# First four token tiles as one group in the projection stage of a hybrid attention layer

## Chip, core and metric

One NeuronCore of a Trainium2 chip runs the whole program. The metric is the device time of one execution in microseconds (us), as the median of several runs.

## What is computed

One layer on 1024 latent and 256 prompt tokens, width 1024. For this case only its front matters: RMSNorm, shift and scale from a conditioning vector, and the projection of the result to keys and values.

```python
def _modulation(cvec, w_ada, b_ada):
    m = jax.nn.silu(cvec) @ w_ada + b_ada
    return m[..., :D_MODEL], m[..., D_MODEL:2 * D_MODEL], m[..., 2 * D_MODEL:]

def _project(x, shift, scale, w_in):
    h = _rmsnorm(x) * (1.0 + scale) + shift
    p = h @ w_in
```

Behind it come a neighbourhood attention, a sliding-window attention, and the merge with an output projection and a final RMSNorm.

## The kernel before

The program has a front, two attention stages (`pairs`, called twice) and a merge (`finish`). Each engine has one instruction stream, written out by hand in program order, and the streams meet only by semaphores (`wait_ge`, `then_inc`). An engine that waits holds up all that stands behind it in its stream. The diff touches `front` alone.

`front` handles ten tiles of 128 tokens, each 1024 wide, in groups `XG` (line 135): tiles 0 and 1, tiles 2 and 3, tiles 4 to 7, and the two prompt tiles 8 and 9. A "chunk" (`CHUNK`, line 138) is one group and one of KD = 8 slices of 128 columns. For a group, ACT and DVE square the tiles with a running sum (`square`, `square_too`), ACT takes the root (`root`), and DVE normalises (`normalise`, lines 629 to 637). For a chunk, PE transposes (`transposed`, line 394) into one of two buffers in PSUM, ACT applies shift and scale (`modulate`, line 538), and DVE splits the result in a high and a low part (`parts`, line 670), since every product of fp32 numbers is taken as three matmuls of parts (high x high, high x low, low x high).

Shift and scale come from the modulation: eight "slabs" of 1 MB of weights (`load_slab`), and for each k, `modulation(k)` on PE, `mod_rows(k)` on ACT, `columns(k)` on PE, `modf_of(k)` on DVE. The loop over k at line 461 interleaves modulation(k + 1), the value matmuls of the first half (`first_values`, 320 of 640 columns) for tiles 0 to 3, columns(k + 1) and the next transposes. After the loop PE takes the keys of tiles 0 to 3 (`keys_chunk(0, k)`, lines 471 and 472) and then "value units" (`value_unit`, line 429): units 4 to 7 are the second value half of tiles 0 to 3, units 8 to 19 both halves of tiles 4 to 9. Before unit 4, the weights of the second half must have been split, by `values_high` on ACT and `values_low` on DVE, in three portions (`VK`). In ACT's stream these stand behind four squares and a root of tiles 4 to 7, in DVE's stream behind their normalisation (lines 595 to 601, 750 to 755):

```python
        for u in range(FIRST_TILES):
            value(u)
        normalise(2)
        for m in range(len(VK)):
            values_low(m)
```

SP issues all loads and stores of `front` in one stream (lines 300 to 359): first the conditioning vector and small constants, then tiles, slabs, the weights of values and keys, and later gate weights, cached values and the stores of v (`store_v`). A value unit's result goes through one of four PSUM accumulators and one of four store buffers (`vst`).

Of the kernel before, what the change touches and what calls it, by code (L numbers as in the profile page):

```python
# [43 lines left out]
P = 128  # L44
# [67 lines left out]
def front(nc, io, block, left, right, right_later, ident, scol, hm, hm_raw, wv, wkb, wt, wraw, craw, w_in, w_hi, w_lo, most):  # L112
# [4 lines left out]
    def sem(name):  # L117
# [8 lines left out]
    junk = left["junk"]  # L126
    sel = left["sel"]
# [26 lines left out]
    small_in, ident_in, const_set, table_in = (sem(n) for n in ("small_in", "ident_in", "const_set", "table_in"))  # L154
    x_in = [sem(f"x_in{g}") for g in range(NX)]
    x_in0b = sem("x_in0b")
# [16 lines left out]
    def narrow(i):  # L173

        return XG[CHUNK[i][0]][1] == 2 and CHUNK[i][0] < PROMPT_G

# [8 lines left out]
    def modulated(i):  # L185

        n = XG[CHUNK[i][0]][1] * P
        c0 = 256 * (i % 4) if narrow(i) else 512 * (i % 2)
        return h32[:, :, :].rearrange("p a b -> p (a b)")[:, c0:c0 + n]

    def modulated_after(i):

        if narrow(i):
            return max(i - 3, 0)
        return i - 1 if i >= 2 * KD + 2 else 2 * KD

    def x(g):

        return (x0[:, 0:2, :], x0[:, 2:4, :], x1, x2)[g]
# [37 lines left out]
    def _(sp):  # L237
        def load_x(g):

            t0, n = XG[g]  # L240
            sp.dma_start(x(g)[:, :, :], io["x"][t0 * P:(t0 + n) * P, :].rearrange("(t p) d -> p t d", p=P)
                         ).then_inc(x_in[g], 16)

        def load_first_x():

            for t, done in ((0, x_in[0]), (1, x_in0b)):
                sp.dma_start(x0[:, t, :], io["x"][t * P:(t + 1) * P, :]).then_inc(done, 16)
# [71 lines left out]
        load_x(2)  # L319
# [5 lines left out]
        load_x(3)  # L325
        sp.wait_ge(xn_done, XG[2][0])
# [48 lines left out]
    def _(pe):  # L375
# [28 lines left out]
        def first_values(g, k):  # L404

            t0, n = XG[g]
            pe.wait_ge(lo_done, CHUNK.index((g, k)) + 1)
            pe.wait_ge(wv_lo, k // 2 + 1)
            for t in range(t0, t0 + n):
                for i, (a, b) in enumerate(((0, 0), (0, 1), (1, 0))):  # L410
                    mm = pe.matmul(v_ps[:, t, 0:HW], hm[:, a, k, t * P:(t + 1) * P], wv[:, b, k, 0:HW],  # L411
                                   start=(k == 0 and i == 0), stop=(k == KD - 1 and i == 2))
                if k == KD - 1:
                    mm.then_inc(mm_done, 1)

        def keys_chunk(g, k):

            t0, n = GROUPS[g]
            pe.wait_ge(lo_done, (g + 1) * KD + k + 1 if g > 0 else 2 * KD)
            if g == 0:  # L420
                pe.wait_ge(wk_lo, k // 2 + 1)
                pe.wait_ge(mod_ready, 2 * KD)
            for i, (a, b) in enumerate(((0, 0), (0, 1), (1, 0))):
                mm = pe.matmul(k_ps[:, 0:n], wkb[:, a, k * P:(k + 1) * P], hm[:, b, k, t0:t0 + n],
                               start=(k == 0 and i == 0), stop=(k == KD - 1 and i == 2))
            if k == KD - 1:
                mm.then_inc(k_mm, 1)

        def value_unit(u):

            t, n = UNITS_V[u]
            pe.wait_ge(lo_done, KD * max([t0 <= t < t0 + tn for t0, tn in XG].index(True) + 1, 2))
# [41 lines left out]
        for j in range(3):  # L474
            transposed(2 * KD + 2 * j)
            transposed(2 * KD + 2 * j + 1)
            value_unit(5 + j)
        transposed(2 * KD + 6)
        transposed(2 * KD + 7)
        pe.wait_ge(k_raw, 1)  # L480
        for k in range(KD):
            keys_chunk(1, k)
        for j in range(4):
            value_unit(8 + j)
            transposed(3 * KD + 2 * j)
            transposed(3 * KD + 2 * j + 1)
# [14 lines left out]
    def _(act):  # L501
        def square(g, t):

            n = XG[g][0] + t
            if t == 0:
                act.wait_ge(x_in[g], 16)
            if n > 0 and g > 0:
                act.wait_ge(sq_done, n)
            act.activation(x1[:, t, :] if g == 0 else junk[:, :], x(g)[:, t, :], ACT.Square, accum_out=ss[:, n:n + 1]).then_inc(sq_done, 1)
# [67 lines left out]
        act.wait_ge(small_in, 48)  # L577
# [5 lines left out]
        square(0, 0)  # L583
        root(0)
        square(1, 0)
        root(1)
        for k in range(KD):
            mod_rows(k)
            if k % 2 == 0:
                first_values_high(k // 2)  # L590
            modulate(2 * k)
            modulate(2 * k + 1)
            if k % 2 == 0:
                keys_high(k // 2)
        for u in range(FIRST_TILES):
            value(u)
        for t in range(XG[2][1]):
            square(2, t)
        root(2)
        for m in range(len(VK)):  # L600
            values_high(m)
        keys(0)
        value(4)
        for j in range(3):
            modulate(2 * KD + 2 * j)
            modulate(2 * KD + 2 * j + 1)
            value(5 + j)
        modulate(2 * KD + 6)
        modulate(2 * KD + 7)
        for t in range(XG[3][1]):  # L610
            square(3, t)
        root(3)
        keys(1)
        for j in range(4):
            value(8 + j)
            modulate(3 * KD + 2 * j)
            modulate(3 * KD + 2 * j + 1)
# [10 lines left out]
    def _(dve):  # L628
        def normalise(g):
# [5 lines left out]
            for t in range(n):  # L635
                dve.tensor_scalar(x(g)[:, t, :], x(g)[:, t, :], rstd[:, t0 + t:t0 + t + 1], None, ALU.mult
                                  ).then_inc(xn_done, 1)

        def modf_of(k):

            dve.wait_ge(small_in, 48)
# [22 lines left out]
        def square_too(n, done):  # L664

            dve.wait_ge(done, 16)
            dve.tensor_tensor_reduce(x1[:, n, :], x0[:, n, :], x0[:, n, :], 1.0, 0.0, ALU.mult, ALU.add, ss[:, n:n + 1]
                                     ).then_inc(sq_done, 1)
# [69 lines left out]
        square_too(1, x_in0b)  # L738
        normalise(0)
        square_too(3, x_in[1])  # L740
        normalise(1)
        for k in range(KD):
            modf_of(k)
            if k % 2 == 0:
                first_values_low(k // 2)
            parts(2 * k)
            parts(2 * k + 1)
# [8 lines left out]
        for j in range(3):  # L756
            parts(2 * KD + 2 * j)
            parts(2 * KD + 2 * j + 1)
            if j == 0:
                keys(0)  # L760
            value(5 + j)
        parts(2 * KD + 6)
        parts(2 * KD + 7)
        normalise(3)
        for j in range(4):
            value(8 + j)
            parts(3 * KD + 2 * j)
            parts(3 * KD + 2 * j + 1)
# [1705 lines left out]
```

## Time and profile before

| | us |
|---|---|
| median of 3 runs | 1133.01 |
| lowest and highest of these | 1131.08, 1134.87 |
| the profiled execution | 1128.62 |
| its span, first to last instruction | 1126.7 |

The profile is of one execution. PE is the matmul engine, PEld its weight loads, DVE, ACT and POOL are the vector, scalar and GpSimd engines, SP issues transfers. Times in rows count from the start of the span. "[3.47 <-DVE x L636]" means that the engine was idle for 3.47 us before the instruction and that the end of that wait came from DVE's instruction of line 636 on x. Matmuls overlap: the length of a group of them reaches a little into the next.

### The profile page before, as it was taken

The numbers are of one execution on the slowest core, as the hardware profiler recorded it, in microseconds if no ns is written. First come the engines' busy times: TensorE is split into PE (matmuls) and PEld (weight loads), VectorE is DVE, ScalarE is ACT, GpSimd is POOL, SyncE is SP. The second block draws the span as 40 slices with busy tenths as digits, with TensorE's granted clock in tenths as the row PEclk, the third lists the DMA queues.
The fourth block names the chain that finished last, engine by engine and source line by source line (L and its number), as shares of the span: only waits on it lengthen the run. The fifth ranks groups of instructions, "written<-read, shape, count | busy, mean of one in ns | idle before, by whom it ended". The sixth has DMA issues, their size and how long they took to land.

```text
span 1126.7 us, 18453 instructions
## 1 busy us (share of the span) xinstructions
PE 1069.3 (95%) x6515; PEld 944.5 (84%) x6515; DVE 772.5 (69%) x1555; ACT 557.1 (49%) x1045; POOL 104.5 (9%) x115
## 2 busy tenths in 40 slices
PE   4989999999999999999899999999999789999997
PEld 2889988888988898888788888778888769898896
DVE  3578767867876786777688688678789666445443
ACT  3542336554663664476477477477477442121111
POOL 0000100000000000000000000000001244352430
PEclk9999999999999999999999999989999999999999
DMA  8823636883984698299489488569579975443630
GB/s 347 330 93 101 206 130 137 168 202 71 182 171 142 137 183 219 53 180 204 150 182 178 94 180 177 139 144 185 111 169 244 263 254 194 139 172 109 203 131 38
DMA packets 319136, 189.01 MB, mean 168 GB/s; under 512 B 256198, under 2 KB 299206, under 8 KB 318028
## 3 DMA queue, kind: packets, MB, share of 16 engines
q1 hardware_dynamic: 305228, 165.97, 60.7%
q10 hardware_dynamic: 13824, 21.96, 5.9%
q8 instruction: 48, 0.79, 0.3%
q14 instruction: 36, 0.29, 0.1%
HBM read 94.27 MB, written 32.78 MB: 113 GB/s over the span
## 4 chain that ended last, share of the span: by engine, by line
PE 62%; DVE 14%; DMA 9%; ACT 6%; SPq 5%; issue 4%; DVEq 0%; ACTq 0%
PE d_ps_pairs L108 15%; PE s_ps_pairs L108 10%; PE y_ps L2130 10%; PE b_ps L108 8%; PE o_ps_pairs L996 5%; DMA xl<-pl 5%; PE v_ps L108 4%; DVE pl L1689 3%; SPq L1120 3%; DVE mn L1612 3%; ACT pr L1375 2%; ACT ph L1395 2%; PE s_ps_pairs L1246 2%; DMA gt<-gates_d 2%; PE v_ps L411 1%
## 5 line engine op out<-in xcount | busy, mean ns | idle before, releaser
L108 PE MATMUL d_ps_pairs<-h,wt 128*128 128x384 f32 (+4 forms) x1848 | 354.8, 348 | 4.1 <-ACT craw L1413 3.4
L108 PEld LDWEIGHTS d_ps_pairs<-h,wt 128*128 128x128 f32 x1848 | 321.5, 190 | 27.0 <-ACT craw L1413 6.4
L108 PE MATMUL s_ps_pairs<-h,wt 128*128 128x512 f32 (+1 forms) x864 | 171.7, 356 | 0.7 <-DVE wt L1710 0.4
L1375 ACT ACTIVATE pr<-s_ps_pairs,mx 128x896 f32<-128x896 f32 (+1 forms) x128 | 124.8, 978 | 77.1 <-DVE mx L1634 76.8
L108 PEld LDWEIGHTS s_ps_pairs<-h,wt 128*128 128x128 f32 x864 | 141.6, 189 | 23.1 <-ACT pr L1375 0.7
L1689 DVE SCALAR_TENSOR_TENSOR pl<-pr,rden,ph 128x896 f16<-128x896 f32 (+1 forms) x128 | 140.1, 1116 | 28.2 <-DMA xl<-pl 20.3
L1395 ACT ACTIVATE ph<-pr,rden 128x896 f16<-128x896 f32 (+1 forms) x128 | 124.7, 1011 | 8.3 <-issue 4.9
L2130 PE MATMUL y_ps<-wo,mg 128*128 128x512 f32 (+1 forms) x504 | 115.3, 389 | 4.6 <-DVE wo L1821 4.6
L2130 PEld LDWEIGHTS y_ps<-wo,mg 128*128 128x128 f32 x504 | 92.1, 190 | 26.4 <-issue 5.8
L1612 DVE TENSOR_REDUCE mn<-s_ps_pairs 128x2 f32<-128x1024 f32 x64 | 78.2, 1221 | 28.6 <-PE s_ps_pairs L1249 25.2
L108 PE MATMUL b_ps<-og,wb 128*128 128x256 f32 x720 | 88.3, 283 | 3.6 <-DVE wb L1821 3.5
L108 PEld LDWEIGHTS b_ps<-og,wb 128*128 128x128 f32 x720 | 86.9, 188 | 4.4 <-DVE wb L1821 4.1
L1011 ACT ACTIVATE otmp<-o_ps_pairs 64x256 f32<-64x256 f32 (+1 forms) x72 | 29.2, 405 | 103.8 <-PE o_ps_pairs L996 72.4
L1865 POOL TENSOR_TENSOR og<-oz,og 128x512 fp32r<-128x512 f32 x4 | 5.2, 1288 | 720.6 <-DVE og L1858 720.6
L2208 DVE SCALAR_TENSOR_TENSOR tp<-gt,b_ps 128x256 f32<-128x256 f32 x80 | 32.0, 419 | 54.5 <-PE b_ps L108 36.2
L108 PE MATMUL v_ps<-wv,h 128*128 128x320 f32 x384 | 60.3, 316 | 4.0 <-DVE wv L661 4.0
L108 PEld LDWEIGHTS v_ps<-wv,h 128*128 128x128 f32 x384 | 58.1, 193 | 4.7 <-issue 4.4
L2041 ACT ACTIVATE mg<-tp 128x256 fp32r<-128x256 f32 x40 | 16.7, 418 | 85.0 <-POOL tp L2078 85.0
L2017 ACT ACTIVATE x_f<-y_f 128x1024 f32<-128x1024 f32 x9 | 9.5, 1060 | 81.6 <-DVE y_f L2247 81.6
L1427 ACT ACTIVATE wt<-wraw 128x1024 fp32r<-128x1024 f32 x36 | 38.1, 1058 | 14.1 <-DMA wraw<-in_w_ka 7.3
L2078 POOL TENSOR_TENSOR tp<-tp 128x256 f32<-128x256 f32 x40 | 36.3, 908 | 83.9 <-DVE tp L2208 83.8
L1413 ACT ACTIVATE craw<-d_ps_pairs 128x384 f32<-128x384 f32 (+4 forms) x77 | 37.7, 489 | 5.7 <-PE d_ps_pairs L108 3.7
(223 smaller groups left out, 1623.6 us busy)
## 6 DMA issues: line engine op xcount, KB each, us to landing
wraw<-in_w_gate SPq DMA_DIRECT2D x24, 512.0 KB, 4.3
gt<-gates_d SPq DMA_DIRECT2D x40, 256.0 KB, 4.6
wada<-in_w_mod SPq DMA_DIRECT2D x6, 1024.0 KB, 9.6
gates_d<-craw ACTq DMA_DIRECT2D x30, 192.0 KB, 3.0
oz<-gates_d SPq DMA_DIRECT2D x20, 256.0 KB, 4.4
oz<-o_d SPq DMA_DIRECT2D x20, 256.0 KB, 3.9
x_f<-in_x SPq DMA_DIRECT2D x10, 512.0 KB, 6.4
y<-y_f SPq DMA_DIRECT2D x9, 512.0 KB, 2.7
```

The lines of the kernel that those rows point to most:

```text
L108: mm = eng.matmul(out, lhs(a, k), rhs(b, k), start=(k == 0 and i == 0), stop=(k == n_k - 1 and i == 2))
L996: mm = pe.matmul(o_ps[:, n % 2, c0 * P:(c0 + nb) * P], v.rearrange("p a c -> p (a c)"), probs(part), start=(part == 0 and (i == 0 or (s == ...
L1120: sp.dma_start_transpose(halves(part, n)[:, t, 0:k, :], src[:, t, 0:k * P]).then_inc(landed[t], 16)
L1375: act.activation(probs_run(s, t, pb * STEPS + s), scores_run(s, t), ACT.Exp, bias=mx[:, t:t + 1], scale=-1.0, accum_out=den[:, t:t + 1]).t ...
L1395: act.activation(ph[:, t, 0:blocks_of(s, t) * P], probs_run(s, t, pb * STEPS + s), ACT.Copy, scale=rden[:, t:t + 1]).then_inc(ph_done, 1)
L1413: act.activation(gst[:, slot, 0:n], d_ps[:, before % 2, 0:n], ACT.Tanh, scale=0.5).then_inc(tanh_done if is_silu(pb, u) else g_done, 1)
L1427: act.activation(wt[:, SLOT[i], 0, :], wraw[:, :], ACT.Copy, scale=KEY_SCALE if A and i == 1 else 1.0).then_inc(w_hi, 1)
L1612: dve.tensor_reduce(mn[:, 0:2], s_ps[:, :, :].rearrange("p (t b) c -> p t b c", b=2)[:, :, 0, :], AX.X, ALU.min).then_inc(m1_done, 1)
L1689: dve.scalar_tensor_tensor(out=pl[:, t, cols], in0=probs_run(s, t, pb * STEPS + s), scalar=rden[:, t:t + 1], in1=ph[:, t, cols], op0=ALU.m ...
L2078: pool.tensor_tensor(tp[j % 2][:, 0, :], tp[j % 2][:, 0, :], tp[j % 2][:, 1, :], ALU.add).then_inc(summed, 1)
L2130: mm = pe.matmul(out or y_ps[:, e, cols], mg[a][:, k, e * P:(e + 1) * P], wo[k][:, b, cols], start=(k == 0 and q == 0), stop=(k == KD - 1 ...
L2208: dve.scalar_tensor_tensor(out=tp[j % 2][:, br, :], in0=g[:, br, :], scalar=1.0, in1=b_ps[:, j % 2, br, 0:CT], op0=ALU.add, op1=ALU.mult). ...
```

## The change

Tiles 0 to 3 become one group: a chunk of it is 512 tokens wide (one transposing step of four tiles, one modulate, one split), and there are 24 chunks instead of 32. In PE's stream the first modulation stands ahead of the first transposes, and transposes run one k further ahead. Squares of each group of four and its normalisation are shared between ACT and DVE. The four small loads go from SP's to ACT's stream; the four first tiles are loaded singly and first. Behind the loop, ACT squares two tiles and splits the second value half directly after the root; DVE squares two, splits, and normalises after that. Two value units run ahead of the transposes of tiles 4 to 7, whose last two steps go into the middle of the second block of keys. SP waits for the squares of tiles 4 to 7 before it loads the gate weights, whose buffers take the squares. The core of the diff:

```diff
-    XG = [(0, 2), (2, 2), (4, 4), (8, 2)]
+    XG = [(0, 4), (4, 4), (8, 2)]
...
-    CHUNK = ([(g, k) for k in range(KD) for g in range(2)]
-             + [(g, k) for g in range(2, NX) for k in range(KD)])
+    CHUNK = [(g, k) for g in range(NX) for k in range(KD)]
...
-        sp.dma_start(ccol[:, :, :], io["c_col"]).then_inc(small_in, 16)
-        sp.dma_start(bcol[:, :], io["b_col"]).then_inc(small_in, 16)
-        sp.dma_start(sel[:, :], io["sel"]).then_inc(small_in, 16)
-        load_first_x()
-        sp.dma_start(ident[:, :], io["ident"]).then_inc(ident_in, 16)
-        load_x(1)
+        for t in range(FIRST_TILES):
+            load_first_x(t)
         load_slab(0)
         load_values_keys(0)
-        load_slab(1)
-        load_slab(2)
+        for k in range(1, 4):
+            load_slab(k)
         load_values_keys(1)
-        load_slab(3)
...
-        sp.wait_ge(xn_done, XG[2][0])
+        load_x(2)
+        sp.wait_ge(sq_done, XG[2][0])
         load_gate(0)
         load_gate(1)
         load_cached_values()
...
-        pe.wait_ge(ident_in, 16)
+        pe.wait_ge(silu_done, 2)
+        pe.wait_ge(small_in, 64)
+        modulation(0)
         transposed(0)
+        columns(0)
         transposed(1)
-        pe.wait_ge(silu_done, 2)
-        pe.wait_ge(small_in, 48)
-        modulation(0)
-        columns(0)
         for k in range(KD):
             if k + 1 < KD:
                 modulation(k + 1)
-            first_values(0, k)
-            if k + 1 < KD:
+                first_values(k, range(1))
                 columns(k + 1)
-                transposed(2 * (k + 1))
-            first_values(1, k)
-            if k + 1 < KD:
-                transposed(2 * (k + 1) + 1)
+                first_values(k, range(1, FIRST_TILES))
+            else:
+                first_values(k, range(FIRST_TILES))
+            if k + 2 < KD:
+                transposed(k + 2)
         for k in range(KD):
             keys_chunk(0, k)
         value_unit(4)
-        for j in range(3):
-            transposed(2 * KD + 2 * j)
-            transposed(2 * KD + 2 * j + 1)
-            value_unit(5 + j)
-        transposed(2 * KD + 6)
-        transposed(2 * KD + 7)
+        value_unit(5)
+        for j in range(2):
+            transposed(KD + 2 * j)
+            transposed(KD + 2 * j + 1)
+            value_unit(6 + j)
+        transposed(KD + 4)
+        transposed(KD + 5)
         pe.wait_ge(k_raw, 1)
         for k in range(KD):
+            if k == 4:
+                transposed(KD + 6)
+                transposed(KD + 7)
             keys_chunk(1, k)
...
+        def normalise_rest(g):
+
+            t0, n = XG[g]
+            act.wait_ge(rstd_done, g + 1)
+            for t in range(2, n):
+                act.activation(x(g)[:, t, :], x(g)[:, t, :], ACT.Copy, scale=rstd[:, t0 + t:t0 + t + 1]).then_inc(xn_done, 1)
...
-        act.wait_ge(small_in, 48)
+        for dst, src in ((ccol[:, :, :], "c_col"), (sel[:, :], "sel"), (bcol[:, :], "b_col"), (ident[:, :], "ident")):
+            act.dma_start(dst, io[src]).then_inc(small_in, 16)
+        act.wait_ge(small_in, 64)
...
         for u in range(FIRST_TILES):
             value(u)
+        square(1, 0)
+        square(1, 2)
+        root(1)
+        for m in range(len(VK)):
+            values_high(m)
+        normalise_rest(1)
+        keys(0)
+        value(4)
+        value(5)
...
-        square_too(1, x_in0b)
+        square_too(0, 1)
+        square_too(0, 3)
         normalise(0)
...
         for u in range(FIRST_TILES):
             value(u)
-        normalise(2)
+        square_too(1, 1)
+        square_too(1, 3)
         for m in range(len(VK)):
             values_low(m)
+        normalise(1)
         value(4)
+        keys(0)
+        value(5)
```

## Rows read from the trace of the kernel before

**Rows 1.** The page, part 1: busy time of each engine.
```profile
PE 1069.3 (95%) x6515; PEld 944.5 (84%) x6515; DVE 772.5 (69%) x1555; ACT 557.1 (49%) x1045; POOL 104.5 (9%) x115
```

**Rows 2.** Busy us (x instructions): PE, PEld, DVE, ACT, POOL; PEclk, DMA, GB/s.
```profile
57.80:61.80 4.00, 0.03 (x1) 0.00 (x0) 3.96 (x7) 2.73 (x4) 0.00 (x0) 1.00 1.01 333
61.80:65.10 3.30, 3.27 (x12) 3.30 (x13) 1.69 (x2) 0.00 (x0) 0.00 (x0) 0.50 0.04 12
86.70:135.70 49.00, 48.74 (x337) 47.21 (x336) 40.78 (x60) 14.66 (x28) 4.79 (x2) 1.00 0.47 144
```

**Rows 3.** Timeline of PE, 10 to 30 us: start, length, instruction.
```profile
14.80 0.69 PE L401 MATMUL t_ps<-ident_sb,x 128*128 128x128 f32 x2 [3.47 <-DVE x L636]
...
15.42 1.94 PE L381 MATMUL mod_ps<-wada,h_raw 128*32 128x256 f32 x16
...
17.86 1.01 PE L391 MATMUL k_ps<-sel,h_raw 128*128 128x2 f32 x4 [0.50 <-ACT h_raw L536]
...
20.83 1.97 PE L411 MATMUL v_ps<-wv,h 128*128 128x320 f32 x6
...
25.93 1.88 PE L381 MATMUL mod_ps<-wada,h_raw 128*32 128x256 f32 x16
```

**Rows 4.** Timeline of SP at the start; then the slab's landing.
```profile
0.75 0.39 SPq L300 DMA_DIRECT2D ccol<-in_c_col  x1
...
4.03 0.47 SPq L253 DMA_DIRECT2D wada<-in_w_mod  x1
...
wada<-in_w_mod SPq DMA_DIRECT2D x1, 1024.0 KB, 10.0
```

**Rows 5.** The chain of waits, one period of the loop: start, length, what.
```profile
38.20 1.00 PE mod_ps L381 x16
39.20 1.08 PE v_ps L411 x6
40.28 0.34 PE k_ps L391 x4
40.62 0.28 PE t_ps L401 x2
40.89 0.88 PE v_ps L411 x6
41.77 0.22 PE t_ps L401 x2
```

**Rows 6.** Timeline of PE, 52 to 62 us.
```profile
52.08 5.74 PE L424 MATMUL k_ps<-h,wkb 128*128 128x512 f32 x24
...
61.83 5.26 PE L108 MATMUL v_ps<-wv,h 128*128 128x320 f32 x24 [4.01 <-DVE wv L661]
```

**Rows 7.** Groups by line and shape: busy us, mean ns, idle before.
```profile
L667 DVE CUSTOM_DVE_ANT_0 x<-x 128x1024 f32<-128x1024 f32 x2 | 2.5, 1226 | 6.7 <-DMA x<-in_x 6.7
...
L547 ACT ACTIVATE h<-t_ps,modf 128x512 f32<-128x512 f32 x8 | 5.9, 776 | 0.0
...
L677 DVE TENSOR_TENSOR h<-h 128x512 fp32r<-128x512 f32 x8 | 5.5, 693 | 0.3
...
L675 DVE CAST h<-h 128x512 fp32r<-128x512 f32 x8 | 3.4, 422 | 0.6 <-ACT h L547 0.6
```

**Rows 8.** Timeline of DVE and ACT, 51 to 64 us.
```profile
51.43 1.81 DVE L704 TENSOR_REDUCE vmax<-vst 128x1 f32<-128x320 f32 x4 [0.43 <-ACT vst L568]
...
52.62 1.05 ACT L509 ACTIVATE junk<-x 128x1024 bf16<-128x1024 f32 x1
...
57.54 2.51 ACT L531 ACTIVATE wv<-h_raw 128x960 fp32r<-128x960 f32 x3
...
57.88 2.74 DVE L636 TENSOR_SCALAR x<-x,rstd 128x1024 f32<-128x1024 f32 x4
...
60.54 2.95 DVE L661 TENSOR_TENSOR wv<-h_raw,wv 128x960 fp32r<-128x960 f32 x3
```

**Rows 9.** DMA issues of 52 to 72 us: count, KB, us to landing.
```profile
v_d<-vst SPq DMA_DIRECT2D x6, 160.0 KB, 8.7
```

More of the change, by code:

```diff
@@ L126, in front @@
     junk = left["junk"]
+    spare = vout[:, :, :].rearrange("p a b -> p (a b)")
     sel = left["sel"]
@@ L152, in front @@
     PROMPT_K = KGROUPS - 1
-    small_in, ident_in, const_set, table_in = (sem(n) for n in ("small_in", "ident_in", "const_set", "table_in"))
-    x_in = [sem(f"x_in{g}") for g in range(NX)]
-    x_in0b = sem("x_in0b")
+    small_in, const_set, table_in = (sem(n) for n in ("small_in", "const_set", "table_in"))
+    x_in = [sem(f"x_in{t}") for t in range(FIRST_TILES)]
     slab_in = [sem(f"slab_in{i}") for i in range(RING)]
@@ L241, in load_x, with load_first_x @@
             sp.dma_start(x(g)[:, :, :], io["x"][t0 * P:(t0 + n) * P, :].rearrange("(t p) d -> p t d", p=P)
[L242 to L247, printed above, removed]
+                         ).then_inc(x_in[g - 1], 16)
+        def load_first_x(t):
+            sp.dma_start(x0[:, t, :], io["x"][t * P:(t + 1) * P, :]).then_inc(x_in[t], 16)
         def load_slab(k):
@@ L402, in transposed, with first_values @@
             mm.then_inc(xt_done, 1)
-        def first_values(g, k):
-            t0, n = XG[g]
-            pe.wait_ge(lo_done, CHUNK.index((g, k)) + 1)
+        def first_values(k, tiles):
+            pe.wait_ge(lo_done, k + 1)
             pe.wait_ge(wv_lo, k // 2 + 1)
-            for t in range(t0, t0 + n):
+            for t in tiles:
                 for i, (a, b) in enumerate(((0, 0), (0, 1), (1, 0))):
@@ L431, in value_unit @@
             t, n = UNITS_V[u]
-            pe.wait_ge(lo_done, KD * max([t0 <= t < t0 + tn for t0, tn in XG].index(True) + 1, 2))
+            pe.wait_ge(lo_done, KD * ([t0 <= t < t0 + tn for t0, tn in XG].index(True) + 1))
             pe.wait_ge(v_hi, u - 3)
@@ L504, in square @@
             n = XG[g][0] + t
-            if t == 0:
-                act.wait_ge(x_in[g], 16)
-            if n > 0 and g > 0:
+            act.wait_ge(x_in[t if g == 0 else g - 1], 16 if g == 0 else 32)
+            if g == 2:
                 act.wait_ge(sq_done, n)
-            act.activation(x1[:, t, :] if g == 0 else junk[:, :], x(g)[:, t, :], ACT.Square, accum_out=ss[:, n:n + 1]).then_inc(sq_done, 1)
+            to = x1[:, t, :] if g == 0 else spare[:, 0:D] if (g, t) == (1, 2) else junk[:, :]
+            act.activation(to, x(g)[:, t, :], ACT.Square, accum_out=ss[:, n:n + 1]).then_inc(sq_done, 1)
         def root(g):
@@ L583, in _ @@
         square(0, 0)
+        square(0, 2)
         root(0)
-        square(1, 0)
-        root(1)
+        normalise_rest(0)
         for k in range(KD):
@@ L590, in _ @@
                 first_values_high(k // 2)
-            modulate(2 * k)
-            modulate(2 * k + 1)
+            modulate(k)
             if k % 2 == 0:
@@ L596, in _ @@
             value(u)
+        square(1, 0)
[7 more added lines that the diff above has]
+        value(5)
+        for j in range(2):
+            modulate(KD + 2 * j)
+            modulate(KD + 2 * j + 1)
+            value(6 + j)
+        for i in range(KD + 4, 2 * KD):
+            modulate(i)
         for t in range(XG[2][1]):
@@ L599, in _ @@
         root(2)
[L600 to L612, printed above, removed]
         keys(1)
@@ L615, in _ @@
             value(8 + j)
-            modulate(3 * KD + 2 * j)
-            modulate(3 * KD + 2 * j + 1)
+            modulate(2 * KD + 2 * j)
+            modulate(2 * KD + 2 * j + 1)
         for u in range(12, 16):
@@ L634, in normalise @@
             dve.wait_ge(rstd_done, g + 1)
-            for t in range(n):
+            for t in range(2):
                 dve.tensor_scalar(x(g)[:, t, :], x(g)[:, t, :], rstd[:, t0 + t:t0 + t + 1], None, ALU.mult
@@ L662, in values_low, with square_too @@
                               ALU.subtract).then_inc(wv_lo, 1)
[L664 to L668, printed above, removed]
+        def square_too(g, t):
+            n = XG[g][0] + t
+            dve.wait_ge(x_in[t if g == 0 else g - 1], 16 if g == 0 else 32)
+            dve.tensor_tensor_reduce(x1[:, t, :] if g == 0 else (craw, gw)[t // 2][:, :], x(g)[:, t, :], x(g)[:, t, :], 1.0, 0.0, ALU.mult,
+                                     ALU.add, ss[:, n:n + 1]).then_inc(sq_done, 1)
         def parts(i):
@@ L745, in _ @@
                 first_values_low(k // 2)
-            parts(2 * k)
-            parts(2 * k + 1)
+            parts(k)
             if k % 2 == 0:
@@ L751, in _ @@
             value(u)
-        normalise(2)
+        square_too(1, 1)
+        square_too(1, 3)
         for m in range(len(VK)):
             values_low(m)
+        normalise(1)
         value(4)
-        for j in range(3):
+        keys(0)
+        value(5)
+        for j in range(2):
+            parts(KD + 2 * j)
+            parts(KD + 2 * j + 1)
+            value(6 + j)
+        for i in range(KD + 4, 2 * KD):
+            parts(i)
+        normalise(2)
+        for j in range(4):
+            value(8 + j)
             parts(2 * KD + 2 * j)
             parts(2 * KD + 2 * j + 1)
[L759 to L768, printed above, removed]
             if j == 0:
```

24 lines of the change are left out of this document (8 added, 16 removed).

## The prediction

> **What bounds the kernel now.** I first read the page's table of engines: TensorE (PE) is busy for 1069.3 of 1126.7 us [rows 1]. That is a mean over stages, so next comes the table by stretches, cut where the chain of work that ended last changes its engine. From 86.7 to 135.7 us, the end of the stage that is changed, PE is busy 48.74 of 49.00 us [rows 2]: nothing but PE sets the time there, and whatever makes the stretch begin earlier makes the attention stages behind it begin earlier, since their loads are all queued on SP behind this stage's. So the change is worth what it saves on PE ahead of 86.7 us. There are three places ahead of it.
>
> Place one is the start. PE runs transposes of tiles 0 and 1, waits 3.47 us for VectorE (DVE) to normalise tiles 2 and 3, transposes these at 14.80, and only then takes the modulation at 15.42, because its queue is in order [rows 3]. The slab for it was issued at 4.03 and landed 10.0 us later, at 14.0 [rows 4]: 1.4 us of the wait was PE's order, not data.
>
> Place two is the loop over k. Its warm period, read from the chain, is modulation 1.00, six value matmuls 1.08, columns 0.34, two transposes 0.28, six value matmuls 0.88, two transposes 0.22: 3.79 us [rows 5]. The two runs of value matmuls are equal work, so 0.20 of the first is a wait (for the low part of h).
>
> Place three is a hole. The key matmuls end at 57.82 (52.08 + 5.74), the second value half starts at 61.83, and PE is idle 4.01 us until DVE's first low part of the weights [rows 6]. In the hole the granted clock falls: the stretch 61.8 to 65.1 is granted 0.50, which is 1.2 GHz [rows 2], and the first 24 value matmuls take 5.26 us [rows 6], where four times the warm six (0.88) would be 3.52 [rows 5]. The hole and the slow stretch cost 4.0 + 1.7 us.
>
> **The change part by part.**
>
> Start. Seven issues stand before the slab now (first at 0.75, slab at 4.03, so 0.47 us each [rows 4]); four do afterwards, so it is issued at 2.6 and lands at 12.6, if the queue drains at the same rate. Bounds: 12.6, or 14.0 if the transfers and not the issues set it. The four small loads go to ScalarE (ACT), about 1.9 us at the same price each, in time in which ACT waits for data anyhow; Silu now waits for the identity too, but is needed only at 12.6. Squares: ACT two, DVE two of 1.23 [rows 7], the last when tile 3 lands; normalisation is shared, two tiles on DVE (four took 2.74 [rows 8]) beside two on ACT, which I price like its square, 1.1 each. I take tile 3 as landing at 9 to 10; square 1.3, root 0.3, reciprocal 0.2, two ACT tiles 2.2: normalised by 13 to 14, under the modulation's cover (12.6 + 1.9 = 14.5). PE then has no wait: transposes of four tiles 1.4 (twice the 0.69 of two [rows 3]), columns from 15.9 instead of 17.86. That is 1.9 us ahead, but a second group of transposes (1.4) and the modulation follow, one tile's values (half of 1.97), columns (about 1.0), three tiles' values (1.5 x 1.97), a third group of transposes, so the third modulation starts at 26.3, where it stood at 25.93 before [rows 3]. By then four more tile transposes are behind it. If the clock rises at the end of this modulation, as it did before (1.88 us for it [rows 3], 1.00 for those of the loop behind it [rows 5]), the start ends 0.4 us behind with 0.45 us of warm transposes done: even.
>
> Loop. The period becomes modulation 1.00, one tile's values 0.44, columns 0.34, three tiles' 1.32, four transposes 0.45: 3.55, if no wait ends later. The chain that could end later: columns end, two small DVE steps 0.4, modulate of 512 columns 0.78, cast 0.42, subtraction 0.69 [rows 7], hand-overs 0.2: 2.5 us; PE has 1.32 + 0.45 + 1.00 = 2.77 to do meanwhile. So the wait is covered with 0.3 to spare. In even passes the split of weights runs on DVE beside modulate, and the cover still holds. Columns wait for ACT's copy of the modulation (0.4), under one tile's values (0.44): no gain, or 0.1 lost. Five periods at 0.24 less give 1.2; bounds 0.5 and 1.2. The end of the loop I take as even: the last pass has more value matmuls left behind its low part and fewer ahead of it. Start and loop together: 0.9, inside the bounds; with the slab at 14.0 it is -0.5.
>
> Hole. Before, ACT did four squares from 52.62, root, then the high parts from 57.54; DVE did four normalisations (57.88, 2.74 us) ahead of the low parts at 60.54 [rows 8]. Now ACT does two squares while DVE, free at 53.24 (51.43 + 1.81), does two: 53.24 + 2 x 1.25 = 55.75, root to 56.05, first high part (2.51 for three) to 57.05, first low part 1.16 to 58.2, PE from 58.3. Idle 0.5 instead of 4.0: gain 3.5. The later low parts come every 1.15, a third of the unit takes PE 1.3: covered. If the clock does not fall in 0.5 us, the 1.74 is saved as well; bounds 0 (the executions that were timed may not all have lost it) and 1.74. The normalisation moves behind the low parts: 58.2 + 2.0, then DVE and ACT two tiles each, until 62.5. Two value units now run ahead of the first transposes (58.3 + 7.0 = 65.3), which cover that; ACT's copy of the keys and of the first unit wait behind it at no cost, since four accumulators are free.
>
> What the reordering adds. The last two groups of transposes go into the middle of the second key block. Its matmuls for k = 6 and 7 then wait for modulate and split (0.78 + 1.11 and hand-overs, twice in a row on DVE) after the transposes, with only k = 4, 5 (0.70 each) in between: I get 0.2 + 0.45 = 0.65 lost, bounds 0 and 1.2.
>
> Queues. SP now waits for eight squares (55.8) before the gate weights, the cached values and the stores of v. That wait moves the first store to 55.8 + 8 x 0.47 = 59.6; with the 8.7 us that such a store took to land in the crowded queue [rows 9] it lands at 68.3 at the latest. ACT's copy of the fifth unit waits for it, and PE's third group of transposes for ACT; PE needs that at 69.7. Cost 0, bound 0.9. The gate weights are first used behind 86.7.
>
> Sum: 0.9 + 3.5 + 1.74 - 0.65 = 5.5 us. The profiled execution took 1128.6 and would take 1123.1. It lies 4.4 below the median of the runs shown (1133.0); no row explains that offset, so I leave it and take the sum from the median: **1127.5 us**.
>
> **The rivals.** TensorE's clock decides between three of them. At the start PE works at the lower of its two rates (1.2 GHz) until the third modulation is nearly done: six value matmuls take 1.97 us there [rows 3] and 0.88 in the loop [rows 5]. I go by these durations there, since the granted clock that the profile prints for the first stretch does not show it. What PE did before the rise: the columns step of the second pass, then transposes, values, transposes and the modulation with no columns step (four matmuls of two columns, 1.01 us [rows 3]) between them.
>
> Earlier rise: the change has such a run, transposes, modulation and values without a columns step, from 16.9 already. If the clock rises at its end (21.1), the columns, values, transposes and modulation from there to 28.2 take about 3.3 instead of 7.1 us: gain 5.5 + 3.8 = 9.3, 1123.7 us. Against it: before, the second modulation and the values behind it did not raise the clock [rows 3].
>
> Later rise: if the longer runs of transposes hold it up, a pass more runs slow, 0.98 + 1.0 + 2.95 + 1.4 + 1.9 = 8.2 instead of 3.55: gain 5.5 - 4.6 = 0.9, 1132.1 us. For it: transposes become four in a row, and before, a pass of values, columns and transposes did not raise it [rows 3]. The Trainium skill (TensorE: Matmul & The Clock Gate, Part 4: PE-mode transpose) says that transposes don't count as activity for the clock as other matmuls do; by that rule this rival is the likelier of the two, and the trace of before, with two transposes at a time, doesn't decide it.
>
> Slower: the same mechanism at the same place, if the slow clock holds for two passes more: 9.2 lost against 5.5, 1136.7 us. It decides from the second slow pass on. For it, nothing in the rows but the longer groups of transposes; against it, that in each pass values, transposes and modulation still follow one another with no columns step between, as ahead of the rise before.
>
> The change doesn't do what it says: DVE or the loads hold the second half up as long as before (x tiles or second-half weights landing late). Then only 0.9 is left: 1132.1 us. Against it: no square and no high part waited for a transfer before [rows 8], and both are wanted only 2 us sooner.
>
> **How the numbers follow.** Forecast 0.55, earlier rise 0.17, later rise 0.14, not done 0.08, slower 0.06. A measurement can tell about 0.3%, 3.4 us. With its terms at their lower bounds the forecast's gain is 3.5 + 0 + 0.5 - 1.2 = 2.8, within that; I give this a tenth of the case: faster 0.55 x 0.9 + 0.17 = 0.67, same 0.05 + 0.14 + 0.08 = 0.27, slower 0.06. The range reaches from the earlier rise, a little further (1122.8), to the later rise and the case not done, a little further as well (1132.5).
>
> **What would show it.** Right: the first modulation starts at 12.6 with no wait of PE for DVE behind it; warm periods of 3.55; the wait of PE for DVE's low parts about 0.5 instead of 4.0 and no stretch at granted 0.50 behind it; 24 values in 3.5; waits of 0.2 and 0.45 in the second key block; the stretch behind it as long as before. Wrong: six or nine value matmuls at the slow rate after the third modulation, PE waiting for h in each period, or a hole that comes back as a wait for normalised tiles or for stores of v.

## The result, and the profile after

The change makes the kernel 9.6 us faster in the first measurement: 1122.42 us (median of 4 runs, 1120.61 to 1123.43) against 1132.05 (4 runs), ratio 0.9914, interval 0.9890 to 0.9939. Measured twice more, each time with new runs of the kernel before on the same chip, it is worth 7.1 us (ratio 0.9937, 0.9913 to 0.9961) and, by its ratio, 5.6 us (0.9950, 0.9932 to 0.9968). The forecast was 5.5 us and 1127.5 us; the direction was right, and the time lies 0.4 us below the range.

The profiled execution takes 1123.18 us, 5.4 less than that of before. First the page's table of engines, then the stretches that answer to [rows 2]: the former hole, and the end of the stage.

```profile
PE 1069.4 (95%) x6515; PEld 944.4 (84%) x6515; DVE 768.6 (69%) x1538; ACT 555.8 (50%) x1036; POOL 104.5 (9%) x115
```
```profile
57.80:61.80 4.00, 4.00 (x30) 4.00 (x29) 2.20 (x4) 2.67 (x3) 0.00 (x0) 1.00 0.98 336
81.30:130.30 49.00, 48.74 (x337) 47.21 (x336) 42.35 (x63) 14.66 (x29) 4.79 (x2) 1.00 0.48 146
```

PE's work is the same. Where it stood idle it now works all 4.00 us at granted 1.00, and the PE-bound end of the stage is the same 48.74 of 49.00, only 5.4 us sooner. So what was gained lies ahead of it, as the forecast had it. PE's timeline (start, length, instruction, idle time and its releaser) shows which places:

```profile
11.71 1.93 PE L367 MATMUL mod_ps<-wada,h_raw 128*32 128x256 f32 x16 [11.71 <-DMA wada<-in_w_mod]
16.54 1.12 PE L387 MATMUL t_ps<-ident_sb,x 128*128 128x128 f32 x4 [2.89 <-ACT x L511]
...
22.39 1.57 PE L396 MATMUL v_ps<-wv,h 128*128 128x320 f32 x9
...
48.97 2.03 PE L396 MATMUL v_ps<-wv,h 128*128 128x320 f32 x12 [1.17 <-DVE h L676]
50.84 5.76 PE L409 MATMUL k_ps<-h,wkb 128*128 128x512 f32 x24
56.84 7.28 PE L108 MATMUL v_ps<-wv,h 128*128 128x320 f32 x48 [0.24 <-DVE wv L659]
...
77.41 1.64 PE L409 MATMUL k_ps<-h,wkb 128*128 128x512 f32 x6
79.28 2.03 PE L409 MATMUL k_ps<-h,wkb 128*128 128x512 f32 x6 [0.22 <-DVE h L676]
81.14 3.69 PE L108 MATMUL v_ps<-wv,h 128*128 128x320 f32 x24
```

The last of these rows is unit 8, the first value unit behind the second block of keys. In the timeline of before it is:

```profile
86.60 3.69 PE L108 MATMUL v_ps<-wv,h 128*128 128x320 f32 x24
```

Against [rows 6], keys begin 1.24 us sooner (50.84, 52.08); from there to the second value half it is 6.00 instead of 9.75 us (61.83 - 52.08), 3.75 gained; and from there to unit 8 (81.14; 86.60 before) 24.30 instead of 24.77, 0.47 gained. The forecast for these three was 0.9, 3.5 and 1.74 - 0.65 = 1.09: in this pair of profiles the sum came out, 5.46 for 5.5. But the first term came by luck, as the experiments show: the clock happened to rise at 22.0 us here (nine values in 1.57 at 22.39) and at 27.6 in the profile of before.

At the start PE waits 2.89 us for normalised tiles, and the reason is ACT. Its timeline:

```profile
2.64 1.28 ACT L575 ACT_TABLE_LOAD   x1 [2.64 <-issue]
9.80 0.22 ACT L575 ACTIVATE scol<-ccol 128x16 f32<-128x16 f32 x1 [5.88 <-DMA ident_sb<-in_ident]
...
11.55 1.04 ACT L497 ACTIVATE x<-x 128x1024 f32<-128x1024 f32 x1
...
14.30 2.19 ACT L511 ACTIVATE x<-x,rstd 128x1024 f32<-128x1024 f32 x2 [0.24 <-DVE rstd L631]
```

ACT waits 5.88 us for the small loads it issued itself, so its first square begins at 11.55. The DMA issues of the first 3 us of after (KB, us to landing), then of the first 3.5 us of before, where the identity stood behind two of the four tiles:

```profile
ident_sb<-in_ident ACTq DMA_DIRECT2D x1, 64.0 KB, 7.6
...
sel<-in_sel ACTq DMA_DIRECT2D x1, 1.0 KB, 5.2
```
```profile
ident_sb<-in_ident SPq DMA_DIRECT2D x1, 64.0 KB, 4.4
...
sel<-in_sel SPq DMA_DIRECT2D x1, 1.0 KB, 1.8
```

And the chain of waits, one period of the loop (as [rows 5]): 3.97 us where 3.55 was forecast and 3.79 stood before.

```profile
28.37 1.00 PE mod_ps L367 x16
29.37 0.63 PE v_ps L396 x3
30.00 0.48 PE k_ps L377 x4
30.48 1.42 PE v_ps L396 x9
31.91 0.44 PE t_ps L387 x4
```

### The profile page after: what moved, and what is told of

It is laid out like the page before. It is cut to its first block, busy times and chain, and to the rows that moved or that the text cites. A ratio compares the mean times of both kernels' runs of the same rounds, so it can differ in the third digit from the quotient of the medians.

```text
span 1120.8 us, 18409 instructions
## 1 busy us (share of the span) xinstructions
PE 1069.4 (95%) x6515; PEld 944.4 (84%) x6515; DVE 768.6 (69%) x1538; ACT 555.8 (50%) x1036; POOL 104.5 (9%) x115
## 4 chain that ended last, share of the span: by engine, by line
PE 67%; DVE 11%; DMA 9%; SPq 5%; ACT 5%; issue 3%; ACTq 0%; DVEq 0%
PE d_ps_pairs L108 19%; PE s_ps_pairs L108 10%; PE y_ps L2129 10%; PE b_ps L108 9%; PE o_ps_pairs L995 6%; DMA xl<-pl 4%; PE v_ps L108 4%; SPq L1119 3%; DVE pl L1688 2%; DVE mn L1611 2%; DMA gt<-gates_d 2%; PE s_ps_pairs L1219 2%; PE s_ps_pairs L1220 2%; ACT pr L1374 2%; PE s_ps_pairs L1245 2%
```

## The experiments

The theory: the gain is the hole behind the loop with its slow stretch, and the new start and loop are worth little. The rival: the start counts, through an earlier rise of the clock. "Keys" below is where the first key block begins, "unit 8" where the second one has ended, and the rise of the clock at the start is read from PE's rows, where equal steps become half as long.

**Each half alone.** The kernel before again; before with the new order behind the loop (e2); and the new kernel with the old order there (e3). The core of e2's edit; e3 puts the same lines back.

```diff
         root(2)
         for m in range(len(VK)):
             values_high(m)
+        normalise_rest(2)
...
-        normalise(2)
+        square_later(1)
+        square_later(3)
         for m in range(len(VK)):
             values_low(m)
+        normalise(2)
```

> The kernel before, unchanged, for a second profile. The medians differ by 9.6 us, the two profiled executions by 5.4 (1128.6 against 1123.2). Theory A: the profiled execution of before was a favourable one ahead of 87 us; here value unit 8 starts 3 to 4 us later than 86.76, since TensorE's clock rises later than 27.6 or falls longer behind the hole, and the execution takes about 1132. Theory B: the 4 us lie in the stages behind; unit 8 starts at 86.8 again, and stretches of granted 0.50 behind 140 us are longer or more. Timed against before: the same, within 0.2%.

Measured: 1.0003 (0.9988 to 1.0018), 1128.48 against 1128.42 us. The clock rises at 24.1 here, and the slow stretch is twice as long (a window of it, then PE's timeline):

```profile
58.30:65.00 6.70, 5.20 (x19) 5.23 (x20) 3.16 (x4) 0.20 (x1) 0.00 (x0) 0.50 0.24 88
```
```profile
59.80 6.16 PE L108 MATMUL v_ps<-wv,h 128*128 128x320 f32 x24 [4.01 <-DVE wv L661]
```

The hole is the same 4.01 us; what follows it costs 6.16 for 24 values, 5.26 in [rows 6]. The next stage begins at 134.68, 1.15 sooner than in the first profile (135.83), and still this execution is 1.5 us longer (1130.12): what lies behind the front takes 990.9 us in the first profile of before, 993.6 here and 990.4 in that of the change, and 986.6 to 994.2 over all eighteen profiles, whatever the kernel.

> The kernel before with only the order behind the loop of the change: squares and normalisation of tiles 4 to 7 shared, second value half split ahead of the normalisation, two value units ahead of the transposes, two transposes in the middle of the second key block. By the rows: hole 4.0 to 0.3 us, slow stretch 1.7 us gone, second key block 1.0 longer: 4.4 us faster, about 1127.6. If the hole costs more in the timed executions than in the profiled one (theory A by way of the hole): 7 to 9 us faster. If the offset lies at the start (theory A by way of the start) or behind (theory B): 4 to 5.

Measured: 0.9944 (0.9927 to 0.9961), 6.4 us faster. The clock rises at 21.5; keys begin at 48.73, unit 8 at 79.99.

```profile
54.74 7.28 PE L108 MATMUL v_ps<-wv,h 128*128 128x320 f32 x48 [0.27 <-DVE wv L675]
```

> The changed kernel with the order behind the loop put back: one group of four tiles, modulation first, four tiles loaded first, small loads on ScalarE's queue, but the old hole. By the rows of the two profiles (value matmuls of the loop end 1.2 us sooner): 1 us faster, about 1131. Theory A by way of the start (the clock rises earlier with the change than it mostly does without): 4 to 6 us faster. The start should show the wait of ScalarE for the identity until 9.8, and the clock's rise near 22 us.

Measured: 1.0001 (0.9982 to 1.0020). The clock rises at 21.5 as in e2, yet keys begin at 50.41.

```profile
60.34 6.36 PE L108 MATMUL v_ps<-wv,h 128*128 128x320 f32 x24 [4.18 <-DVE wv L653]
```

The hole's order alone brings all of the gain, the start and loop alone none. At the same rise of the clock the new start and loop take 1.7 us longer (50.41 - 48.73).

**The small loads.** The conditioning vector goes first on SP with a semaphore of its own, and Silu waits for it alone (e4); the change unaltered beside it on another chip (e5).

```diff
+        sp.dma_start(ccol[:, :, :], io["c_col"]).then_inc(c_in, 16)
         for t in range(FIRST_TILES):
             load_first_x(t)
...
-        act.wait_ge(small_in, 64)
+        act.wait_ge(c_in, 16)
```

> The changed kernel with one edit: the conditioning vector is loaded first on SP's queue with a semaphore of its own, and Silu waits for it alone; the identity, sel and the bias column stay on ScalarE's queue. In the profile of after ScalarE waited until 9.8 us for the identity, its squares ended at 13.7 instead of about 11, and TensorE stood idle for 2.9 us behind the first modulation. Theory: the late small loads cost that wait; here the first transposes start at about 14.2 instead of 16.5 and the whole is 2 us faster than after, about 1120.4. Rival: the clock gives it back, since the rise stays at the same time (22 us) and what runs sooner runs slowly: 0.5 to 1 us only.

Measured: 0.9931 (0.9906 to 0.9956). Silu at 3.46, first square at 5.71, and PE's first transposes at 14.25 with no wait, 2.3 us sooner than in the change. But the clock rises at 24.3:

```profile
14.25 1.12 PE L388 MATMUL t_ps<-ident_sb,x 128*128 128x128 f32 x4
...
20.44 2.75 PE L397 MATMUL v_ps<-wv,h 128*128 128x320 f32 x9
```

Nine values still take 2.75 at 20.44 (1.57 at 22.39 in the change), and keys begin at 50.61, for 50.84. So the loads are what held ACT, and in this profile the clock took 2.1 of the 2.3 us back. The ratio does not stand apart from the change's own (0.9914 to 0.9950), so a gain in time is not shown.

> The changed kernel, unchanged, timed again beside the kernel before with more executions. The parts by themselves gave a ratio of 0.9944 (hole alone) and 1.0001 (start and loop alone). Theory A: the parts add up, the ratio is about 0.9945 (6 us), and the 9.6 us of the first measurement lay high by the chance of the clock in few executions. Theory B: the parts help each other and the ratio is 0.9914 (9.6 us) again.

Measured: 0.9937, given above; rise 22.4, PE's wait 3.01, unit 8 at 81.2.

**The clock at the start.** Dummy matmuls of a constant tile, which nothing reads, stand ahead of the first transposes or the first modulation to bring the clock up: 74 in before (e6), 64 in the change (e7), 36 in before (e9).

```diff
+        for i in range(n):
+            pe.matmul(v_ps[:, i % 4, 0:P], ones[:, :], ones[:, :], start=True, stop=True)
```

> The kernel before with 74 matmuls of a constant tile that nothing reads, from 1.5 us on and between the two first transposing steps, in time in which TensorE stood idle. Theory (the start is bound by TensorE at the lower clock): the clock is up before the first modulation; from 15 us on the work up to the third modulation takes about half, and the whole is 4 to 5 us faster than before. Rival (the start is bound by the slabs' loads or by the chain over ScalarE and VectorE): under 2 us.

> The changed kernel with 64 such matmuls ahead of the first modulation. It takes the chance of the clock's rise out of the comparison of the two starts, with e6: if the changed start and loop are really slower at an equal clock (late small loads, period 3.97 against 3.79), the value matmuls of the loop end 1 to 2 us later here than in e6, while the whole is 4 to 5 us faster than e6 by the hole. If the start of the change is worth its 0.9 us, they end 1 us sooner.

Measured: 1.0044 (1.0028 to 1.0061) and 0.9943 (0.9923 to 0.9962). Both had too many: the dummies ran until 20.85 and 18.5 and held back the first modulation. They still allow one comparison with the clock up from the first modulation on: from it to the keys before takes 32.3 us (21.16 to 53.43), the change 34.1 (18.48 to 52.60). These stretches do not hold quite the same work: before takes its first four tile transposes ahead of the first modulation, the change takes them behind it, about 0.5 us. For equal work the new loop is some 1.3 us longer at equal clock.

> The kernel before with 36 matmuls of a constant tile that nothing reads (two instructions each, which e6 had not allowed for), 26 from 1.5 us on and 10 between the first two transposing steps, ending before 11 and 14 us. In e6 and e7 the loop took 32.3 us from the first modulation to the keys at the higher clock throughout, where before took 35.4 to 36.6. Theory (the lower clock at the start costs 3 to 5 us): first modulation at 14.6 as before, keys from 47 to 48 instead of 50 to 52, the whole 3 to 4 us faster. Rival (loads or the chain over the other engines set the start): keys from 50, under 1 us.

Measured: 0.9988 (0.9970 to 1.0005), no gain that the interval shows. The clock was up, and fell again behind small waits of PE: for the copy of the modulation, a slab and h (0.50, 0.41 and 0.48 us). e11 below has the same waits and its clock stays up, so they alone do not decide it. Two stretches of e9, in the columns of [rows 2]:

```profile
14.50:18.40 3.90, 2.77 (x37) 1.35 (x36) 1.54 (x5) 2.14 (x5) 0.00 (x0) 1.00 0.98 410
18.60:25.30 6.70, 6.63 (x36) 5.32 (x36) 2.76 (x10) 1.40 (x3) 0.00 (x0) 0.50 1.02 412
```

**The hole without idleness.** 17 dummies in before's hole: the wait stays, PE does not stand still.

```diff
             keys_chunk(0, k)
+        for i in range(17):
+            pe.matmul(t_ps[:, 0, 0:P], ones[:, :], ones[:, :], start=True, stop=True)
         value_unit(4)
```

> The kernel before with 17 matmuls of a constant tile in the hole, between the keys of tiles 0 to 3 and the second value half; they end before the second half's weights are split, at 61.7. Only the slow stretch is taken away, the hole of 4.0 us stays. In three profiles with the hole the first 24 value matmuls took 5.3, 6.2 and 6.4 instead of 3.5. Theory: the idle time lowers the clock: here they take 3.5, and the whole is 1.7 to 2.8 us faster than before. Rival (the clock falls for another reason): 5.3 or more again, no change.

Measured: 0.9982 (0.9959 to 1.0005), 1.7 us by medians, not told apart from none by the interval. The profile is clear:

```profile
56.63 3.96 PE L474 MATMUL t_ps<-ones 128*128 128x128 f32 x34
60.78 3.77 PE L108 MATMUL v_ps<-wv,h 128*128 128x320 f32 x24 [0.20 <-DVE wv L663]
```

24 values in 3.77 where 5.26 to 6.36 stood behind an idle hole in five profiles: with the same wait for the weights, but PE at work, the clock did not fall. So it is PE's idleness that brings it down here.

**The loop and the second key block.** The change with e4's load, the transposes directly behind the modulation, all values behind the columns, and the last transposes at k == 2 (e8; e14 is the same kernel on another chip); with 32 dummies before the first modulation (e10, and e15 the same). Before with the hole's order and k == 2, with e9's dummies (e11) and without (e16), beside the change once more (e13).

```diff
                 modulation(k + 1)
-                first_values(k, range(1))
+                if k + 2 < KD:
+                    transposed(k + 2)
                 columns(k + 1)
-                first_values(k, range(1, FIRST_TILES))
+            first_values(k, range(FIRST_TILES))
...
-            if k == 4:
+            if k == 2:
                 transposed(KD + 6)
```

> The changed kernel with three edits: the conditioning vector first on SP (as e4); the next transposes between modulation and columns, and all four tiles' values behind columns; the last two transposing steps ahead of the third instead of the fifth piece of the second key block. Expected: warm period 3.97 to 3.85 or less (columns no longer wait for ScalarE's copy), second key block 1 us shorter: 2 us faster than e4, 4 faster than after. If columns do not wait for the copy but for something else, the period stays at 3.97.

Measured: 0.9882 (0.9859 to 0.9905). The period is 3.98 (modulations at 27.75 and 31.73), although nothing of DVE's is wanted behind the modulation any more. PEld's two rows show what is left there, and PE's rows the second key block:

```profile
28.75 0.42 PEld L388 LDWEIGHTS t_ps<-ident_sb,x 128*128 128x128 f32 x4 [0.41 <-issue]
29.32 0.52 PEld L378 LDWEIGHTS k_ps<-sel,h_raw 128*128 128x128 f32 x4 [0.16 <-ACT h_raw L529]
...
73.03 1.63 PE L410 MATMUL k_ps<-h,wkb 128*128 128x512 f32 x6
74.49 1.03 PE L388 MATMUL t_ps<-ident_sb,x 128*128 128x128 f32 x8
75.28 4.45 PE L410 MATMUL k_ps<-h,wkb 128*128 128x512 f32 x18
79.57 3.69 PE L108 MATMUL v_ps<-wv,h 128*128 128x320 f32 x24
```

The same 0.41 us gap of weight loads stands behind the modulation, now put down to nothing. Before and in the change, the profile puts a gap of 0.41 there down to DVE's low part of h. In the chain the four transposes behind it take 0.59 us, where they take 0.44 in the change. The columns still wait 0.16 us for ACT's copy of the modulation. And the second key block, with its two transposing steps, runs through: 7.34 us from the first of these (72.23) to unit 8, where the change takes 8.39 (72.75 to 81.14).

The 8.39 is one value of several. From the end of unit 7 to unit 8, six profiles with this order of the block take 8.19 and 8.18 (e5, e13), 8.39 (after), 9.13 (e4), 9.34 (e2) and 9.64 us (e7). They differ by a wait that begins with the first store of v. ACT's copy of unit 4 writes over the buffer that this store reads, and it stands ahead of ACT's modulate of tiles 4 to 7; behind the copy, DVE's steps for the keys stand ahead of its split of these tiles. SP, ACT, DVE and PE of e7:

```profile
59.80 17.09 SPq L282 DMA_DIRECT2D v_d<-vst  x8
67.97 0.83 ACT L570 ACTIVATE vst<-v_ps 128x320 f32<-128x320 f32 x2 [4.91 <-issue]
68.44 0.48 DVE L710 TENSOR_REDUCE vmax<-vst 128x1 f32<-128x320 f32 x1 [6.64 <-ACT vst L570]
74.37 0.78 ACT L549 ACTIVATE h<-t_ps,modf 128x512 f32<-128x512 f32 x1 [3.61 <-DVE h L683]
75.29 0.63 PE L393 MATMUL t_ps<-ident_sb,x 128*128 128x128 f32 x4 [0.61 <-ACT h L549]
```

The first store is issued at 59.80 and lands 8.1 us later, ACT copies at 67.97, and PE's third group of transposes waits at 75.29. The first store lands after 5.9 us in e5 and e13, 6.8 in the change, 7.6 in e4, 7.8 in e2 and 8.1 in e7: the later it lands, the longer the block.

> The kernel of e8 again, beside the changed one on one chip. Its front is 1.6 us shorter in the profile (128.8 against 130.4 for the start of the next stage). Expected: 1.5 to 3 us faster than e13; 6 us, as the ratios of e8 and e5 say, would be chance.

> The changed kernel, unchanged, a third time. If the gain is what the profiles show in the changed stage (projections of the next stage from 130.4 instead of 135.3), the ratio is 0.9957 (4.9 us); if executions with the hole lose more than the profiled ones show, 0.993 or less again (7 to 9 us).

Measured on one chip: 0.9916 (0.9898 to 0.9935) and, for the change, 0.9950: e14 is 3.8 us faster. But its clock rose at 19.9 in the profile, that of e13 at 26.6, the earliest and the latest of the new start; unit 8 begins at 77.60 and 82.90. How much of this is the order and how much the clock, these two runs do not tell.

> The kernel of e8 with 32 such matmuls ahead of the first modulation, ending before 12 us. Expected: keys from 46.5 to 47.5 instead of 50.3, 3 us faster than e8: about 1114, or 0.985 to 0.986 of before. If the loads of the slabs set the start then: keys from 49 or later, 1 us.

> The kernel of e10 again (with matmuls that nothing reads ahead of the first modulation). Its front is 4.2 us shorter than that of e8 in the profile. Expected: 3 to 4 us faster than e14; if equal, as their two ratios say, then what the higher clock saves at the start is lost again behind the stage.

Measured: 0.9899 (0.9873 to 0.9924) and 0.9903 (0.9882 to 0.9924). With the clock up from about 7 us on, PE waits for the slabs instead (e10):

```profile
12.04 1.07 PE L374 MATMUL mod_ps<-wada,h_raw 128*32 128x256 f32 x16 [0.46 <-DMA wada<-in_w_mod]
...
15.62 1.07 PE L374 MATMUL mod_ps<-wada,h_raw 128*32 128x256 f32 x16 [0.59 <-DMA wada<-in_w_mod]
```

e15 is 1.8 us faster than e14 beside it by medians, and e10 is no faster than e8 (0.8 us slower); their intervals overlap, so the 3 us that were expected of the dummies are not shown. The kernels of e8 and e10 are both faster than before and the change, by about 10 to 13 us against before.

> The kernel before with the order behind the loop of the change (as e2), its two late transposing steps ahead of the third piece of the second key block, and the matmuls of e9: the old start and loop with the repaired hole. If the old start and loop are better by 1 to 2 us at an equal clock, this is 1 to 2 us faster than e10; if the changed start is worth something, slower.

> The kernel before with the order behind the loop of the change and the two late transposing steps ahead of the third piece of the second key block: e11 without the added matmuls, e2 with a second key block that doesn't wait. Expected: 1 us faster than e2, 5.5 to 6.5 faster than before. Against e13 it shows what the start and the loop of the change are worth with the hole repaired: equal or 1 us faster than e13 if they are worth nothing.

Measured: 0.9908 (0.9885 to 0.9931) and 0.9937 (0.9916 to 0.9958). In e11 the clock stayed up, behind the very start at which it fell in e9; the same stretch of e11:

```profile
18.60:25.30 6.70, 6.34 (x55) 5.58 (x56) 3.99 (x13) 3.17 (x7) 0.00 (x0) 1.00 1.03 413
```

PE does 55 matmuls there at granted 1.00, where e9 did 36 at 0.50. e11 and e10 differ by 0.9 us, e16, the old start with the repaired hole, and the change beside it by 1.4 (1120.79, 1122.20); with six or seven executions each, the intervals overlap. In the profiles the key block of e16, from the first transposes to unit 8, is 0.45 us shorter (7.73, 8.18).

## Why the prediction was right and wrong

**What bounds the kernel** was right. The PE-bound end of the stage kept its 48.74 of 49.00, and what came off PE ahead of it came off the total: 5.46 us at unit 8, 5.4 in the two profiled executions. That these two agree so closely is chance, since what lies behind the front scatters by 7.6 us from profile to profile.

**The hole** was right and is the whole gain (e2 6.4 us, e3 0). PE's wait became 0.24, forecast 0.5.

**Its slow stretch** was under-sized. I took 1.74 from one profile. A row of 24 such values takes 3.7 without the hole (e14 3.69, e12 3.77), and behind it 5.26, 6.16, 6.36, 6.03 and 5.26 (before, e1, e3, e6, e9): 1.6 to 2.7 lost, at a mean of 2.1. I had bounded it by 0 and 1.74, as if the one profile were the worst case.

**Start and loop** were wrong: 0.9 forecast (set inside its bounds, without a sum), 1.7 lost with the rise at the same time (e2 with e3) and 1.3 from the first modulation on at equal clock (e6 with e7), nothing shown either way in time (e3, e16). Three steps failed.
- "In time in which ACT waits for data anyhow": I priced the four small loads by their issue and not by their landing beside 2 MB of tiles. The squares stand behind Silu in ACT's stream, so Silu was needed long before 12.6. PE's cover was gone, and 2.89 us of wait came. The slab did its part (11.7, forecast 12.6).
- "So 0.20 of the first is a wait (for the low part of h)": e8 shows the gap with transposes behind the modulation too, so reordering the values had nothing to save. The columns step grew instead (0.48 for 0.34) with only one tile's values ahead of it, which fits its wait for ACT's copy of the modulation, and the nine values took 1.42 for 1.32; no run takes that wait away alone. The period rose by 0.18 and did not fall by 0.24.
- "The end of the loop I take as even": the wait before the last values is 1.17 instead of 0.60 us (0.61 in e2 and e16, 1.17 in e3, e5 and e13), 0.57 lost.

**The second key block** lost 0.84 instead of 0.65 by its order (8.18 in e13, 7.34 without waits in e8), within its bounds. **The queues** were put at nothing, with a bound of 0.9: SP's wait for the squares ends at 54.3, the first store goes out at 58.0 (52.25 before), and PE waits for its landing by way of ACT and DVE, 0.2 us in the profile of after, none in e5 and e13, 0.95 to 1.46 in e4, e2 and e7. The step that failed is the one from ACT's copy of the fifth unit to PE's third group of transposes: DVE's steps for the keys, 4.0 us, lie between, so a store that landed at 64.8 was late already, where the forecast allowed 68.3.

**The clock rivals.** The rise comes at 21.5 to 27.6 us in five profiles with the old start, and at 19.9 to 26.6 in seven with the new. Neither rival is what happened: the time of the rise changes from execution to execution by more than the change moves it. The rule of the Trainium skill (TensorE: Matmul & The Clock Gate, Part 4: PE-mode transpose) that transposes don't count as activity the way other matmuls do would make it later with four in a row; the traces do not show this: e14 has four transposes in a row behind each modulation too, and its rise at 19.9 is the earliest of all. With a scatter of 6 us no run decides it. The earlier rise in the profile of after (22.0) repaid what the start lost, and that is why the wrong term had the right sign.

**The time and the range.** The profiled execution would take 1123.1, I wrote; it took 1123.18. I then set the sum on the median of three runs, 4.4 us higher ("no row explains that offset, so I leave it"). That is the step by which the time was missed: 82 later executions of before, in four groups on three chips, have medians of 1127.24 to 1128.75, within 1.4 of the profiled one, while single ones run from 1123.4 to 1133.1. The three runs lay at the upper end of that scatter and beyond it. The range had the same fault: it was made of cases and term bounds, with nothing for a median of few executions that differ by 10 us among themselves. Why the first measurement gave 9.6 us and the later ones 7.1 and 5.6 is not settled. The change took the same time in all three (medians 1122.42, 1121.59, 1122.20); it was before that ran longer in the first. All four of its runs there took 1131.0 or more, as 9 of the 82 later ones did, so chance alone is a poor explanation, and no run shows another cause.

## What to carry to other kernels

A wait of several us on the bounding engine is worth more than its length, since the clock falls with it: look for work queued ahead of the operand that ends the wait, and move that behind it. A small load that gates an engine belongs ahead of the large ones (e4 shows it on SP's queue); price it by its landing. Follow a wait for a store through every engine behind it: its price can fall two engines later. Make a forecast against the profiled execution, and put the scatter of executions in the range before the cases.

## What the hardware showed

- A 1 KB load issued on ACT's queue at 1.2 us, beside SP's tiles, took 5.2 us to land, and 64 KB 7.6. On SP's queue the 1 KB took 1.8 ahead of the tiles, and the 64 KB 4.4 behind two of them. The Trainium skill (DMA: Bandwidth & Descriptors, Queues, rings and completion order) says that a load's semaphore write lands only after all earlier writes of the same DMA engine, whichever queue they came by. These landings agree with it; no run separates this from the data's own wait.
- Behind a run of modulation matmuls (32 columns of weights each) the next weight load began 0.41 us after the last of theirs had ended, for values (before, change) and for transposes (e8) alike.
- After 4.0 us of idleness the granted clock went to 0.50 for 3.3 us in one execution and 6.7 in another of the same kernel; after 0.24 to 0.27 us it stayed at 1.00.
- In e9 and e11, with the same start, the clock fell for 6.7 us in the one and not in the other.
- The first store of v (160 KB), issued behind eight loads on SP's queue, took 5.9 us to land in one execution of the change and 6.8 in another (e5, after), and up to 8.1 (e7).
